# Sample recurrence of a gated-linear-attention layer: the state as the moving operand, the queries in four column tiles

## What was changed

The product of queries and state swaps its operands. Before, 128 x 128 of the state were stationary and 8 columns of queries moved, twice for each sequence. After, the queries of one sequence, zero-padded to 32 columns (q_pad), are stationary in one of four column tiles, and the 256 columns of its state move; the padding puts the rows of head h at 8h, so that four steps add up in one 128 x 256 result with tokens on partitions. The order of steps becomes head by head within each half of the sequences, and the last step moves from beat 67 to 66. ScalarE copies each half's result out (o_tok), and a new step at beat 67, sample_out, forms the products within the 8 tokens for all heads and adds o_tok, turned back to channels on partitions by a product with a permuted identity. VectorE zeroes q_pad once a layer and copies the queries into it twice.

```diff
+SAMPLE_AT = (53, 55, 57, 59, 61, 63, 65, 66)
+
+
+def half_head(k):
+
+    return divmod(k, GH)
+
+
+def state_no(k):
+
+    half, h = half_head(k)
+    return 2 * h + half
+
+
 def side_steps():
...
     for k in range(8):
-        put(53 + 2 * k, "sample_gla", k, (0, 1, 3))
+        put(SAMPLE_AT[k], "sample_gla", k, (0, 1, 3))
+    put(67, "sample_out", 0, (2,))
     for k in range(2):
...
         att_p = place("att_p", [P, 2, 512])
+        probs0_at = top[0]
         probs0 = place("probs0", [P, 768])
...
         k_stack = place("k_stack", [P, 2, GH * DK], F32R, at=mix0 + 28 * T1)
+        o_tok = place("o_tok", [P, 2, 256], at=top[0])
         v_stack = [place("v_stack0", [P, 1024], F32R), place("v_stack1", [P, 1024], F32R, at=att0)]
...
         probs = [probs0, probs1]
+        q_pad = place("q_pad", [P, GH * (P + TS)], at=probs0_at)
...
-                h, half = divmod(k, 2)
+                half, h = half_head(k)
                 if k:
                     wait_step(l, "sample_gla", k - 1)
                 src = k_stack[0:96, half, DK * h:DK * h + DK].bitcast(F32).unsqueeze(1).to_broadcast([96, 4, DK])
                 sel = const[0:96, C_BSEL:C_BSEL + 4].unsqueeze(2).to_broadcast([96, 4, DK])
                 v(dve.tensor_tensor(k_sel[0:96, :, :], src, sel, ALU.mult))
                 v.mark("k_sel", l, k)
+
+            def sample_queries(l, half):
+
+                if half:
+                    wait_step(l, "sample_gla", GH - 1)
+                else:
+                    v(dve.memset(q_pad[:, :], 0.0))
+                    v.settle()
+                dst = q_pad[:, :].rearrange("p (h x) -> p h x", h=GH)[:, :, 0:P]
+                dst = dst.rearrange("p h (j c) -> p h j c", j=4)[:, :, :, 0:TS]
+                src = lev_q[:, :, SEQ + 32 * half:SEQ + 32 * half + 32].rearrange("p h (j t) -> p h j t", j=4)
+                for h in range(GH):
+                    v(dve.tensor_copy(dst[:, h], src[:, h]))
+                v.mark("queries", l, half)
...
             def sample_state(l, k):
-                h, half = divmod(k, 2)
+                half, h = half_head(k)
                 wait_step(l, "sample_gla", k)
...
                 for k in range(8):
-                    if beat == 51 + 2 * k:
+                    if beat == (SAMPLE_AT[k - 1] if k else 51):
                         sample_sel(l, k)
+                if beat in (50, SAMPLE_AT[GH - 1]):
+                    sample_queries(l, int(beat != 50))
                 if beat in (68, 70):
...
                         a.mark(name, l, k)
-                    elif name == "sample_gla" and k == 7:
+                    elif name == "sample_gla" and k % GH == GH - 1:
+                        half = k // GH
                         wait_step(l, name, k)
-                        a(act.activation(o_c[:, :, SEQ:TOK], side[:, 3, :].rearrange("p (c n) -> p c n", c=8), ACT.Copy))
+                        a(act.activation(o_tok[:, half, :], side[:, 3, 256 * half:256 * half + 256], ACT.Copy))
+                        a.mark("sample_tok", l, half)
+                    elif name == "sample_out":
+                        wait_step(l, name, k)
+                        a(act.activation(o_c[:, :, SEQ:TOK], side[:, 2, :].rearrange("p (c n) -> p c n", c=8), ACT.Copy))
                         a.settle()
...
                 for k in range(STATES):
-                    load(state[:, k, :, :], ins["state"][l, k], state_in[k])
+                    load(state[:, k, :, :], ins["state"][l, state_no(k)], state_in[k])
...
                     wait_mark(pool, "sample_state", l, k)
-                    load(outs["state_s"][l, k], state[:, k % STATES, :, :], state_out[k % STATES])
+                    load(outs["state_s"][l, state_no(k)], state[:, k % STATES, :, :], state_out[k % STATES])
                     if 1 <= k and k - 1 + STATES < 8:
 
                         m = k - 1
                         pool.wait_ge(state_out[m % STATES], 16 * state_load(l, m))
-                        load(state[:, m % STATES, :, :], ins["state"][l, m + STATES], state_in[m % STATES])
+                        load(state[:, m % STATES, :, :], ins["state"][l, state_no(m + STATES)], state_in[m % STATES])
                 for m in range(8 - STATES, 8):
...
                 READ_BY[("pv", k)] = [("pv", k)]
-            READ_BY[("sample_gla", 7)].append(("sample_gla", 7))
+            READ_BY[("sample_gla", GH - 1)].append(("sample_tok", 0))
+            READ_BY[("sample_gla", 7)].append(("sample_tok", 1))
+            READ_BY[("sample_out", 0)] = [("sample_out", 0)]
             for k in range(4):
...
                 elif name == "sample_gla":
-                    h, half = divmod(k, 2)
+                    half, h = half_head(k)
                     pe.wait_ge(state_in[k % STATES], 16 * state_load(l, k))
                     wm("k_sel", l, k)
-                    for t in range(2):
-                        c = 2 * h + t
-                        n = 32 * half
-                        mm(side[:, 3, SMP * c + n:SMP * c + n + 32], v_gla[0:SMP, 2, P * c:P * c + P],
-                           att_s[0:SMP, SMP * h + n:SMP * h + n + 32], True, False)
-                        for b in range(4):
-                            n = 32 * half + TS * b
-                            mm(side[:, 3, SMP * c + n:SMP * c + n + TS], state[:, k % STATES, b, P * t:P * t + P],
-                               lev_q[:, h, SEQ + n:SEQ + n + TS], False, b == 3)
+                    if h == 0:
+                        wm("queries", l, half)
+                    for b in range(4):
+                        mm(side[32 * b:32 * b + 32, 3, 256 * half:256 * half + 256],
+                           q_pad[:, P * h + 32 * b:P * h + 32 * b + 32], state[:, k % STATES, b, :],
+                           h == 0, h == GH - 1)
                     for b in range(4):
                         last = mm(side[:, b // 2, 256 * (b % 2):256 * (b % 2) + 256], k_sel[0:96, b, :],
                                   v_stack[half][0:96, DV * h:DV * h + DV])
+                elif name == "sample_out":
+                    wm("sample_tok", l, 1)
+                    for c in range(8):
+                        pe.matmul(side[:, 2, SMP * c:SMP * c + SMP], v_gla[0:SMP, 2, P * c:P * c + P],
+                                  att_s[0:SMP, SMP * (c // 2):SMP * (c // 2) + SMP], start=c == 0, stop=False,
+                                  skip_group_check=True)
+                    pick = ident.rearrange("p (j h t) -> p h j t", j=4, h=GH)
+                    o4 = side[:, 2, :].rearrange("p (h c n) -> p h c n", h=GH, c=2)
+                    for half in range(2):
+                        for c in range(2):
+                            out = o4[:, :, c, 32 * half:32 * half + 32].rearrange("p h (j t) -> p h j t", j=4)
+                            last = pe.matmul(out, o_tok[:, half, P * c:P * c + P], pick, start=False, stop=True,
+                                             skip_group_check=True)
                 elif name == "gla_norm":
```

## The program it belongs to

```python
def step(S, inp):
    qi, ki, vi, ai = inp
    b = jnp.cumsum(ai, axis=2)
    o = jnp.einsum('bhtd,bhde->bhte', qi * jnp.exp(b), S)      # queries against the state
    decay = jnp.exp(jnp.where(causal, b[:, :, :, None, :] - b[:, :, None, :, :], -jnp.inf))
    att = jnp.einsum('bhtd,bhsd,bhtsd->bhts', qi, ki, decay)
    o = o + jnp.einsum('bhts,bhse->bhte', att, vi)             # plus what lies within the 8 tokens
    b_last = b[:, :, -1:, :]
    S = jnp.exp(b_last[:, :, 0, :])[..., None] * S + jnp.einsum('bhsd,bhse->bhde', ki * jnp.exp(b_last - b), vi)
    return S, o
```

## Baseline

| | |
|---|---|
| median of 3 runs | 2471.39 us (2470.91 to 2476.7) |
| time of the profiled execution | 2476.7 us |
| its span in the profile | 2476.6 us |
| TensorE products (PE) busy | 2391.9 us, 97% |
| VectorE (DVE) busy | 1391.8 us, 56% |
| ScalarE (ACT) busy | 1039.9 us, 42% |
| chain of waits that ended last | PE 83%, DVE 9%, ACT 4%, issue 3% |

### Profiler output for the unedited kernel

The page is one execution under the profiler, slowest core; times in us unless marked ns, Lnnn a source line. Parts: engine busy times, 40 slices in busy tenths (PEclk is TensorE's granted clock), DMA queues, the critical chain, the costliest instruction groups (busy, mean ns, idle before and its releaser), DMA issues.

```text
span 2476.6 us, 43076 instructions
## 1 busy us (share of the span) xinstructions
PE 2391.9 (97%) x16192; PEld 2340.3 (94%) x16192; DVE 1391.8 (56%) x2324; ACT 1039.9 (42%) x1813; POOL 71.6 (3%) x110
## 2 busy tenths in 40 slices
PE   7999999899999999999999999998999999999998
PEld 7999998789999999999999999987899999999998
DVE  5666666665554545456656666566555455544443
ACT  5344355553433333333343443556433333333332
POOL 0010000000000000000000100000000000000000
PEclk9999999999999999999999999999899999999999
DMA  7334553223444444445553435532234444444453
GB/s 256 115 105 142 180 196 122 89 91 113 146 152 147 146 147 151 146 153 182 188 198 111 145 128 180 185 104 85 94 120 153 145 151 148 145 154 145 153 193 121
DMA packets 97125, 360.65 MB, mean 146 GB/s; under 512 B 11376, under 2 KB 11376, under 8 KB 96128
## 3 DMA queue, kind: packets, MB, share of 16 engines
q1 hardware_dynamic: 85824, 312.51, 37.7%
q0 software_dynamic: 9840, 43.02, 4.8%
q10 hardware_dynamic: 1296, 2.67, 0.3%
HBM read 341.59 MB, written 20.50 MB: 146 GB/s over the span
## 4 chain that ended last, share of the span: by engine, by line
PE 83%; DVE 9%; ACT 4%; issue 3%; DMA 0%; DVEq 0%; POOL 0%; ACTq 0%; POOLq 0%
PE main L1421 75%; PE side L1421 7%; DVE w_lo L379 3%; ACT w_hi L983 1%; ACT probs L1140 1%; PE side L1425 1%; ACT tc L1180 1%; DVE ta L394 1%; DVE small L697 0%; DVE probs L692 0%; DMA x_first<-in_x_pairs 0%; DVE sums L394 0%; DVE probs L719 0%; DVE q_a L394 0%; DVE ta L507 0%
## 5 line engine op out<-in xcount | busy, mean ns | idle before, releaser
L379 DVE TENSOR_TENSOR w_lo<-raw,w_hi 128x512 fp32r<-128x512 f32 x1192 | 822.1, 701 | 970.7 <-ACT w_hi L983 962.2
L983 ACT ACTIVATE w_hi<-raw 128x512 fp32r<-128x512 f32 x1192 | 739.9, 629 | 1019.3 <-PE main L1421 1006.7
L1421 PE MATMUL main<-xg_hi,w_hi 128*128 128x320 f32 x3488 | 1108.8, 318 | 32.5 <-DVE w_lo L379 25.6
L1421 PE MATMUL main<-xg_lo,w_hi 128*128 128x320 f32 x3488 | 1091.1, 313 | 0.0
L1421 PE MATMUL main<-xg_hi,w_lo 128*128 128x320 f32 x3488 | 1090.2, 313 | 0.0
L1421 PEld LDWEIGHTS main<-xg_hi,w_hi 128*128 128x128 f32 x3488 | 667.6, 191 | 45.4 <-DVE sq_sum L422 15.6
L1421 PEld LDWEIGHTS main<-xg_lo,w_hi 128*128 128x128 f32 x3488 | 667.8, 191 | 2.0
L1421 PEld LDWEIGHTS main<-xg_hi,w_lo 128*128 128x128 f32 x3488 | 667.0, 191 | 0.0
L1421 PE MATMUL main<-branch_hi,w_lo 128*128 128x320 f32 x768 | 237.3, 309 | 0.0
L1421 PE MATMUL main<-branch_lo,w_hi 128*128 128x320 f32 x768 | 237.3, 309 | 0.0
L1421 PE MATMUL main<-branch_hi,w_hi 128*128 128x320 f32 x768 | 237.3, 309 | 0.0
(11 more groups left out here) (218 smaller groups left out, 1468.0 us busy)
## 6 DMA issues: line engine op xcount, KB each, us to landing
raw<-in_w_stream SPq DMA_DIRECT2D x596, 512.0 KB, 3.3
state<-in_state POOLq DMA_DIRECT2D x16, 512.0 KB, 4.8
out_state_s<-state POOLq DMA_DIRECT2D x16, 512.0 KB, 2.9
x_first<-in_x_pairs ACTq DMA_DIRECT2D x8, 320.0 KB, 15.0
w_pool<-in_w_pool POOLq DMA_DIRECT2D x2, 1024.0 KB, 9.7
cache_k<-in_cache_k POOLq DMA_DIRECT2D x2, 1024.0 KB, 5.5
cache_v<-in_cache_v POOLq DMA_DIRECT2D x2, 1024.0 KB, 8.6
out_k_window<-in_cache_k_tok POOLq DMA_DIRECT2D x2, 960.0 KB, 10.3
```

The source lines that it names most:

```text
L379: dve.tensor_tensor(w_lo[i][:, :], raw[s0 % 4][:, 512 * s:512 * s + 512], w_hi[i][:, :].bitcast(F32), ALU.subtract).then_inc(lo_ready, 1)
L983: act.activation(w_hi[i][:, :], raw[s0 % 4][:, 512 * s:512 * s + 512], ACT.Copy).then_inc(hi_ready, 1)
L1421: return pe.matmul(out, lhsT, rhs, start=start, stop=stop)
```

## Expected

TensorE was taken to set the pace: 41 us removed less 17 us added saves 24 us, less 6.4 us for returning results, about -18 us, giving 2454 us, with 2441 to 2466 us for eight cases in ten.

## Measured

The edit saved 1.1% of the run time.

| | before | after |
|---|---|---|
| median of 4 runs each | 2471.56 us (2470.91 to 2476.7) | 2445.48 us (2444.4 to 2449.76) |
| ratio after to before | | 0.9891, 95% interval 0.9879 to 0.9903 |
| profiled execution, its span | 2476.7 us, 2476.6 us | 2444.4 us, 2442.6 us |
| mean granted TensorE clock | 0.980 | 0.984 |

What follows compares the result with a forecast made beforehand.

Steps and rivals of the forecast that it cites:

- TensorE sets the pace: Middle of a layer's input projection: TensorE busy all 7.00 us of the window, so its savings come off the end nearly whole.
- sixteen stretches of 2.58 us go away: Ahead of the state update, eight steps in two layers: 20 records each at 0.129 us removed, 41 us in all.
- the forecast's 0.129 us: Time per record in the 2.58 us ahead of the state update, taken as a floor even for 8 moving columns.
- not all four tiles at once: New state products: second record of one tile beside the first of the next, 1.08 us per step.
- strict order: Two-tile case: records start in program order, overlapping only pairwise, 1.08 us plus 0.14 us, 1.2 us a step.
- 17 us: Cost added by the new state products over sixteen steps, at 5 x 0.216 = 1.08 us each.
- its chain: Pairwise overlap of records across column tiles, inferred from four cache_k records followed by the next group after 0.27 us.
- 3.2 us a layer for the returning step: Step returning the results: 16 records at 0.129 us, eight at 0.108 us, 0.3 us of waits; 6.4 us both layers.
- The zeroing and the copies on VectorE and ScalarE: Query zeroing and copies on VectorE, result copies on ScalarE, claimed to fall in time both have spare.
- The way to slower: Quarter-filled array lowers the granted clock around every step: 27 us, ending at 2481 us; chance of slower by over 0.3%: 0.04.

## Afterwards

### Why the prediction was right, but for one step

The main cause of the 26 us is that the four products of queries and state now run side by side in four column tiles of the array. The stretch ahead of the state update shrank from 2.58 us to 0.57 us, sixteen times. With the four sequences put into one tile, and everything else as in the changed kernel, the stretch was 1.84 us and the kernel took 2466.6 us, beside 2473.4 us for the kernel before on the same chip: 7 us faster instead of 26.

Point by point:

- That TensorE sets the pace, so that its savings reach the end nearly whole: right. 32.2 us saved less 6 us given back is 26.2 us. That the medians differ by 26.1 us, so nearly the same, is luck: the interval of the ratio spans 24 to 30 us, and the sum leaves out 3.4 us of clock. With the rest of the product left out too, the time fell by another 6 to 9 us, where 9.1 us was expected.
- That sixteen stretches of 2.58 us go away, although 16 of 20 records move only 8 columns: right. In the kernel before with only the products within the 8 tokens moved away, 16 state records stood 0.106 us apart; the forecast's 0.129 us is the mean of a step in which the two kinds of products alternate. The Trainium skill, "TensorE: Matmul & The Clock Gate", section "LDWEIGHTS (loading the stationary operand)", puts a weight load at the number of stationary columns over 1.2 in ns, an estimate of 107 ns for 128 columns. The spacing in the trace agrees with it; no run here shows that the load is what sets it.
- That the second record of one tile would run beside the first of the next, "but not all four tiles at once", 5 x 0.216 = 1.08 us: this step failed. All four tiles run at once, and the second records follow on all of them 0.23 us later: 2 x 0.216 us and 0.14 us more, 0.57 us. The same eight records in two tiles took 0.98 us, where strict order would give 1.2 us, and in one tile 1.84 us, so 0.11 to 0.14 us beyond the records stand in every variant; the runs do not tell what they are. The forecast made 17 us of what is 9 us, which is 8.2 of the 8.5 us from 2454 us to 2445.5 us. The Trainium skill, "TensorEngine Tiling (Array Packing)", section "Key Properties", says that different tiles can load weights and multiply in parallel. The trace agrees: at 264.78 us six loads are open while four products run.
- The forecast took its chain from a pair of tiles in the trace before, by one distance: four cache_k records of 128 columns in two tiles of 64, and the next group 0.27 us later. Narrow windows over the cache_k records alone, which the forecast did not use, settle it. Stretch, its length, PE busy (records running), clock, DMA:

```profile
524.20:524.22 0.02, 0.01 (x1) 1.00 0.00 0
524.22:524.24 0.02, 0.02 (x2) 1.00 0.00 0
...
524.34:524.36 0.02, 0.02 (x2) 1.00 0.00 0
524.36:524.38 0.02, 0.02 (x3) 1.00 0.00 0
524.38:524.40 0.02, 0.02 (x4) 1.00 0.00 0
```

  Two records start within some 0.02 us, the other two 0.16 us later, again together. In a chain the second product would have started a record (0.108 us) after the first. In the run with one tile the four products also add into the same places of the output, which might have held them apart by itself. But here the k_a products use the same two tiles, write other columns, and still start only at 524.48 us, 0.11 us after the second cache_k records: it is the tile that they queue for.
- 3.2 us a layer for the returning step: 3.0 us measured.
- The zeroing and the copies on VectorE and ScalarE, in time that both have spare: right, about 1 us more for each and no new wait on the path.
- The way to slower, a granted clock that falls around each quarter-filled step: it did not happen. The clock over the first step is 1.00, where the kernel before had 0.76. The profile of before loses 1.7 us there in each layer, the profile after nothing. The forecast had these 3.4 us in no term. Why the clock fell there is known in part: it went with the first step's narrow products (below), but the seven later steps of the first layer had the same twenty records and kept 1.00.

Of the two things that the change does, the swap with its tiles carries most. Put back into the steps, the products within the 8 tokens cost 5 us (2450.5 us); the other 21 us are the swap. The order matters: in the kernel before, grouping alone shortened each later step by 0.9 us, yet that kernel ended 6.6 us later than the one before, because its first loop of gates and branch projections grew from 497.7 us to 517.5 us. With the same products grouped as sixteen of 32 columns in place of eight of 64, that loop took 496.7 us and the kernel ended 2.6 us earlier than the one before (2472.1 beside 2474.6 us).

What stays open: why the jump back of a loop cost more in that run, and what besides the narrow products brought the clock down at the first step alone.

### What to carry to other kernels

When one operand has few columns (8 here), consider making it the stationary one, padded to 32, and spread the independent products over the four column tiles. Here that, with four of the twenty records moved elsewhere, turned a stretch of 2.58 us into eight records in 0.57 us; the results then lie turned, and bringing them back cost 3.0 us a layer. Count the records on the busiest tile, not all records. Before assuming a queue, look in windows of some 0.02 us for how many records start together: a pair of tiles is enough to see it, and the distance to the next group is not.

### What the runs showed of the hardware that was not expected

- Column tiles scale almost fully: 1.84, 0.98 and 0.57 us for the same eight records in one, two and four tiles, 3.2 times with four.
- The granted clock fell at a long row of products with few moving columns although TensorE was busy throughout: 0.83 over 265 to 275 us in the kernel before. It was 0.68 in the kernel before with all products within the 8 tokens put into its first step, 48 narrow records in a row, and 1.00 after the change. The row alone does not explain it, as the later steps of the kernel before show (length, then PE, PEld, DVE, ACT, POOL busy, clock, DMA):

```profile
264.00:275.00 11.00, 11.00 (x68) 10.71 (x68) 6.25 (x11) 3.92 (x5) 0.53 (x1) 0.84 0.28 96
275.00:300.00 25.00, 25.00 (x179) 24.11 (x178) 16.14 (x27) 8.09 (x13) 2.11 (x4) 1.00 0.56 189
```

- A loop's jump back can cost more when the program ahead of it changes. With the products within the 8 tokens formed as eight in place of sixteen in each layer ahead of it, the loop took 517.5 us; with sixteen, grouped in the same place, 496.7 us, and 497.7 us in the kernel before. The second layer's loop showed no such excess: its longest idle time at a jump was 1.3 us. The Trainium skill, "Runtime: NRT & Kernel Launch", section "Instruction fetch mechanics", says that a taken branch to a target outside the two pages held makes the engine wait for a fetch. The two gaps fit it. The profile has a queue of instruction fetches, which moved three packets of 16 KB between 730 and 752 us in the kernel before and four in the slower one, but it does not say for which engine, so the mechanism is argued, not shown.
